# Two gathers of 4 KB for each expert row of 8 KB, in a two-layer trunk on eight cores

### Which function is being tuned?

```python
def peer(h, w_query, sub_keys, u, v):      # u, v: 16384 x 2048 float32
    def block(xt):                         # 128 tokens
        q = (xt @ w_query).reshape(PEER_TOKEN_BLOCK, PEER_HEADS, 2, PEER_HALF)
        sc = jnp.einsum('thpd,pnd->thpn', q, sub_keys)
        s_top, i_top = lax.top_k(sc, PEER_TOPK)
        ...
        g = jax.nn.softmax(s_fin, axis=-1)
        ue = u[experts]
        ve = v[experts]
        a = jax.nn.gelu(jnp.einsum('thkd,td->thk', ue, xt))
        return jnp.einsum('thk,thkd->td', g * a, ve)
...
for layer in range(DEPTH):
    h = h + attention(rms_norm(h, norm[layer]), ...)       # differential, then sliding window
    h = h + peer(rms_norm(h, ffn_norm[layer]), ...)
```

### What does the change do?

The tables are seen as 32768 rows of 1024 values. Each slot's expert number is first kept as a float and then turned into two indices, 2e and 2e+1. Each gather of 128 rows of 8 KB becomes two gathers of 128 rows of 4 KB into the two halves of the same buffer; the consumer waits for both. Ring, order and products stay.

```diff
+PARTS = 2
+PART = UNIT // PARTS
...
-                idx=sb("idx" + tag, [P, slots], U32, c=c), ua=sb("ua" + tag, [P, slots], c=c),
+                ids=sb("ids" + tag, [P, slots], c=c), idx=sb("idx" + tag, [P, PARTS, slots], U32, c=c), ua=sb("ua" + tag, [P, slots], c=c),
...
         def wait_landed(eng, unit):
-            eng.wait_ge(landing(unit), 16 * LANDING[unit])
+            parts = 1 if RING_ORDER[unit][0] in PIECE0 else PARTS
+            eng.wait_ge(landing(unit), 16 * parts * LANDING[unit])
...
-                    last = nc.vector.scalar_tensor_tensor(out=b["idx"][part, slots], in0=b["sel"][part, 0, head, ranks],
+                    last = nc.vector.scalar_tensor_tensor(out=b["ids"][part, slots], in0=b["sel"][part, 0, head, ranks],
                                                           scalar=float(NKEYS), in1=b["sel"][part, 1, head, ranks],
                                                           op0=ALU.mult, op1=ALU.add)
+                mark(last)
+                v.wait_ge(dve_step, marked())
+                for part in range(PARTS):
+                    last = nc.vector.tensor_scalar(b["idx"][:, part, slots], b["ids"][:, slots], float(PARTS), float(part), ALU.mult, ALU.add)
                 last.then_inc(idx_ready, 1)
...
-                g.indirect_dma_start(raw[:, unit % RING, :], None, d[kind + str(layer)],
-                                     bass.IndirectOffsetOnAxis(ap=peers[layer]["idx"][:, k:k + 1], axis=0)).then_inc(landing(unit), 16)
+                for part in range(PARTS):
+                    g.indirect_dma_start(raw[:, unit % RING, part * PART:(part + 1) * PART], None, d[kind + str(layer)],
+                                         bass.IndirectOffsetOnAxis(ap=peers[layer]["idx"][:, part, k:k + 1], axis=0)).then_inc(landing(unit), 16)
...
-        shared[f"u{n}"] = x["peer_u"][n]
-        shared[f"v{n}"] = x["peer_v"][n]
+        shared[f"u{n}"] = x["peer_u"][n].reshape(-1, PART)
+        shared[f"v{n}"] = x["peer_v"][n].reshape(-1, PART)
```

### What did one profiled run look like?

The page is one execution under the profiler, slowest core; times in us unless marked ns, Lnnn a source line. Parts: engine busy times, 40 slices in busy tenths (PEclk is TensorE's granted clock), DMA queues, the critical chain, the costliest instruction groups (busy, mean ns, idle before and its releaser), DMA issues.

```text
span 1678.3 us, 11244 instructions; the slowest of 8 cores (1651.8 to 1678.3 us)
## 1 busy us (share of the span) xinstructions
PE 1231.2 (73%) x3784; PEld 715.0 (43%) x3784; DVE 937.5 (56%) x1455; ACT 480.4 (29%) x804; POOL 452.2 (27%) x378
## 2 busy tenths in 40 slices
PE   5999996899665766675676576576668879837677
PEld 3788885577422222232232232232226657612232
DVE  4955547798865665433333333333327778785532
ACT  4734442677412011100000000000016767521100
POOL 1000025000334433533433443443400000224441
PEclk9888897999878887977887888787899999957889
DMA  9984463289699999999999999999997869579997
GB/s 295 301 298 168 161 184 107 102 273 339 229 332 341 337 339 340 331 342 337 339 338 335 341 336 340 338 339 335 342 332 242 286 211 323 168 272 329 343 334 256
DMA packets 69096, 488.13 MB, mean 291 GB/s; under 512 B 8240, under 2 KB 8384, under 8 KB 10416
## 3 DMA queue, kind: packets, MB, share of 16 engines
q0 software_dynamic: 48976, 346.58, 61.2%
q1 hardware_dynamic: 20064, 140.85, 25.0%
HBM read 486.34 MB, written 1.05 MB: 290 GB/s over the span
## 4 chain that ended last, share of the span: by engine, by line
PE 37%; DMA 36%; DVE 11%; issue 9%; ACT 4%; POOL 2%; SPq 1%; another core or an unknown queue 1%; DVEq 0%; ACTq 0%
DMA raw<-in_u,idx 31%; PE ps L990 15%; PE ps L373 7%; PE ps L374 6%; PE ps L375 6%; DVE wlo L318 4%; DMA raw<-in_qkv 3%; POOL raw L925 2%; DMA raw<-in_v,idx 2%; ACT whi L311 2%; DVE raw L944 1%; ACT diag L967 1%; DVE s_sb L626 0%; PE ps L797 0%
## 5 line engine op out<-in xcount | busy, mean ns | idle before, releaser
L990 PE MATMUL ps<-raw,diag 128*128 128x512 f32 x1280 | 649.4, 668 | 359.4 <-ACT diag L967 339.6
L944 DVE CUSTOM_DVE_ANT_0 raw<-raw,xg 128x2048 f32<-128x2048 f32 x160 | 366.6, 2291 | 491.4 <-DMA raw<-in_u,idx 491.2
L990 PEld LDWEIGHTS ps<-raw,diag 128*128 128x128 f32 x1280 | 269.7, 216 | 737.9 <-issue 411.7
L318 DVE TENSOR_TENSOR wlo<-raw,whi 128x1024 fp32r<-128x1024 f32 x264 | 336.5, 1289 | 150.1 <-ACT whi L311 148.4
L925 POOL DMA_INDIRECT raw<-in_v,idx x160 | 223.3, 1396 | 513.2 <-PE ps L990 482.3
L311 ACT ACTIVATE whi<-raw 128x1024 fp32r<-128x1024 f32 x264 | 277.1, 1057 | 212.8 <-PE ps L375 203.4
L373 PE MATMUL ps<-whi,hT 128*128 128x512 f32 x656 | 281.0, 428 | 47.9 <-DVE wlo L318 44.7
L374 PE MATMUL ps<-wlo,hT 128*128 128x512 f32 x656 | 269.4, 411 | 0.0
L375 PE MATMUL ps<-whi,hT 128*128 128x512 f32 x656 | 269.1, 410 | 0.0
L925 POOL DMA_INDIRECT raw<-in_u,idx x160 | 184.0, 1150 | 296.5 <-DVE idx L891 238.8
L373 PEld LDWEIGHTS ps<-whi,hT 128*128 128x128 f32 x656 | 130.8, 199 | 99.3 <-DVE wlo L318 50.7
(11 more groups left out here) (177 smaller groups left out, 581.4 us busy)
## 6 DMA issues: line engine op xcount, KB each, us to landing
raw<-in_qkv SPq DMA_DIRECT2D x48, 1024.0 KB, 19.4
raw<-in_o SPq DMA_DIRECT2D x32, 1024.0 KB, 6.1
raw<-in_pq SPq DMA_DIRECT2D x32, 1024.0 KB, 8.0
raw<-in_bq SPq DMA_DIRECT2D x16, 1024.0 KB, 6.4
raw<-bias_rows POOLq DMA_DIRECT2D x32, 128.0 KB, 3.2
raw<-in_kv SPq DMA_DIRECT2D x4, 1024.0 KB, 13.9
raw<-in_u,idx POOLq DMA_INDIRECT x160, 12.9
raw<-in_v,idx POOLq DMA_INDIRECT x160, 16.8
```

Of the source, the lines that this page charges most:

```text
L318: nc.vector.tensor_tensor(wlo[:, s % SPLITS, :], piece_raw(name, n), whi[:, s % SPLITS, :].bitcast(F32), ALU.subtract).then_inc(lo_done, 1)
L944: nc.vector.tensor_tensor_reduce(out=rows, in0=rows, in1=xg[:, :], scale=1.0, scalar=0.0, op0=ALU.mult, op1=ALU.add, accum_out=b["ua"][:, ...
L990: last = nc.tensor.matmul(ps[:, q, :], peers[layer]["diag"][:, k % G, :], raw[:, unit % RING, q * NB:(q + 1) * NB], start=(k == 0), stop=( ...
```

### What were the times without the change?

| | before |
|---|---|
| time, median of 3 | 1689.97 us (1665.03 to 1691.85) |
| span of the profiled execution, slowest core | 1678.3 us (cores 1651.8 to 1678.3) |
| PE busy | 1231.2 us, 73% |
| VectorE (DVE) busy | 937.5 us, 56% |
| ScalarE (ACT) busy | 480.4 us, 29% |
| GpSimd (POOL) busy | 452.2 us, 27% |
| DMA | 488.13 MB, mean 291 GB/s |
| gathers of in_u and in_v | 160 and 160, 12.9 and 16.8 us from issue to landing |
| chain that ended last | DMA raw<-in_u,idx 31% of the span, PE L990 15% |

### Faster or slower?

New time over old: 1.0266, so slower.

| | before | after |
|---|---|---|
| time, median of 3 | 1689.97 us | 1711.13 us (1703.84 to 1747.28) |
| ratio after to before | 1 | 1.0266, 95% interval 1.0197 to 1.0334 |
| span of the profiled execution | 1678.3 us | 1709.3 us (cores 1686.5 to 1709.3) |
| GpSimd (POOL) busy | 452.2 us | 891.4 us |
| DMA packets, bytes | 69096, 488.13 MB | 115179, 488.17 MB |

A forecast was written before the change was run, and what follows sets the result against it. The prediction took the DMA engines to bound the expert gathers (0.99 busy, 337 GB/s), with GpSimd taking over: 0.9 us a cycle over 40 cycles, 1690 + 36 = 1726 us, a little for packets, 1728 us; range 1680 to 1805 us.

The forecast's parts named there:

- GpSimd becomes a limit: Expert gathers: sixteen gathers, 19.4 us, plus 6.4 us of waits make 25.8 us of GpSimd per four slots, against 24.9 us now.
- the idle time: GpSimd in the expert gathers: idle about 10.7 us per four-slot cycle, paying for nearly all of the second gather.
- That GpSimd takes over from the DMA engines, with the packets adding only a little: Expert gathers: GpSimd exceeds the DMA's 24.9 us by 0.9 us a cycle, 36 us over 40; packets raise 1726 to 1728 us.
- Gathers wait for VectorE's product: Expert gathers: one meeting a VectorE operation of 2.2 to 2.3 us takes 1.6 us more; four per cycle, 6.4 us.
- The way to no loss: Expert gathers: excess stays about 0.7 us per slot, GpSimd needs 22.2 us a cycle, under DMA's 24.9 us; time stays 1690 us.
- The index operations: VectorE: three small added operations per head, worth a few microseconds at most.

### Why was the prediction right, and which step of it failed?

The outcome was as forecast: slower by 2.7% (1.0266, interval 1.0197 to 1.0334), 1711.13 us against a forecast of 1728 us. Like for like the kernel went from 1665.03 us to 1711.13 and 1703.84 us, 39 to 46 us more, where 38 us were forecast. The forecast counted from the old kernel's median of 1690 us, which is 25 us above 1665.03 us; with a rise up to 8 us larger than forecast, that leaves the 17 us by which 1728 us lie above 1711.13 us. That the rise was met so closely is in part luck, as the failed step below shows.

**The main cause.** Gathering each expert row as two rows of 4 KB lowers the rate at which the always busy DMA engines deliver: from 338 to 327.5 GB/s (medians of the eight cores between 620 and 1200 us, in the first expert stage). Four slots are 8 buffers of 1.049 MB, so 24.8 us at 338 and 25.6 us at 327.5 GB/s; times 40 such cycles that is 32 us, of the 40 us by which the median core's span grew (1657.6 to 1697.4 us). The slowest cores' spans differ by 31 us (1678.3 and 1709.3 us). That the DMA work is the cause is shown by taking the other limit away: with VectorE's product cut to 128 of 2048 columns, in both the old and the changed kernel, GpSimd's gathers take 0.94 to 0.95 us, GpSimd is waiting for buffers for 145.5 of 580 us in the changed kernel, and the changed kernel is still 2.7% slower than the old one by medians (1710.65 and 1665.03 us) and 3.2% by the ratios (1.0296 / 0.9973), with 328 against 338 GB/s. It is the rows' size rather than the number of gathers: with as many gathers, but each of 64 rows of 8 KB into every second partition, all eight cores moved 336 or 337 GB/s between 620 and 1140 us. That kernel was still 1.7% slower than the old one, mainly by its cores 0 and 1, which dropped to 290 and 292 GB/s after 1140 us; it also fetched the rows of 64 tokens twice, so that it is the size is less firmly shown than that it is the DMA work.

**GpSimd becomes a limit: right.** The forecast for GpSimd was 19.4 us for sixteen gathers and 6.4 us for waits beside VectorE's products, 25.8 us for four slots. Measured: 358 gathers in 580 us on the slowest core, 25.9 us for sixteen; the gathers' mean of 1.32 us is 0.38 us over the 0.94 us of a gather alone, so 6.0 us for sixteen. GpSimd's waits for buffers in these 580 us fell from 313.1 to 1.8 us. (The 313.1 us are 13.4 us for four slots, more than the 10.7 us of one wait that the forecast took for the idle time; the sum did not use it.) And this limit is real by itself: the old kernel with its 8 KB packets, and GpSimd filled up to 25.3 us for four slots with work that moves nothing by DMA, took 1696.5 and 1703.4 us against 1678.06 us. With GpSimd at 18.7 us it lost at most 0.5% (1667.6 and 1671.4 against 1663.85 us).

**That GpSimd takes over from the DMA engines, with the packets adding only a little: this is the step that failed.** The forecast had the DMA engines at their old 24.9 us for four slots and gave 36 us of the loss to GpSimd alone; a cost of the half-sized packets it had no row for, and it added 2 us for it. The DMA engines' own time grew to 25.6 us (328 GB/s, with the product cut short), about the same as GpSimd's 25.3 to 26.0 us on the eight cores. Without GpSimd's part the loss was as large, so the two do not add. The total came out right by luck, because both rose to nearly the same height. On cores 2 and 6, the slowest, the changed kernel moved 322 and 323 GB/s, less than the 326 to 329 GB/s with the product cut short; there GpSimd's 26.0 and 25.9 us may have set the last of the time, which was not separated.

The Trainium skill, "DMA: Bandwidth & Descriptors", section "Why small descriptors are slow (HBM only)", names a fixed cost of about 3 cycles for each packet beside one cycle for each 32 bytes. By that section of the Trainium skill a packet of 4 KB would cost 131 cycles and one of 8 KB 259, so an estimate of 1.2% more for the same bytes. The direction agrees with the trace, but the rate fell by 3% (338 to 328 GB/s), and the measurement decides.

**Gathers wait for VectorE's product: right.** A gather takes 0.94 us alone and up to 3.1 us beside a product of 2.29 us; with the product at 0.29 us the longest gather between 620 and 1200 us takes 1.28 us on the slowest core. The Trainium skill, "GPSIMD Engine Reference", section "8. Key points", says that GpSimd shares its SBUF interfaces with VectorE and contends with instructions that have two SBUF inputs; the product is one, and the trace agrees.

**The way to no loss did not come.** It needed the time that gathers lose beside VectorE's products to stay at 0.7 us for each slot, as it was; a slot now has four gathers, and it rose to 4 x 0.38 = 1.5 us. With nearly all of it taken away by the short product, the kernel was still 2.7 to 3.2% slower.

**The index operations: right.** VectorE's added index operations were to cost a few microseconds at most. Alone, with one gather of 8 KB rows kept, they gave 0.9986 (0.9955 to 1.0017) of the old time.

### What carries over to other kernels?

Where DMA engines are busy all the time, the slack of the engine that issues is not free room to cut transfers finer: halving 8 KB rows to 4 KB cost 3% of the rate with bytes and order unchanged. Nor does a busy share near 1 show that the DMA engines set the pace: it was 0.99 also where GpSimd did, filled up to 25.3 us for four slots. Before doubling the instructions of a queue, put its time for one round of the loop beside the DMA's, with the waits beside other engines in it (here 25.9 us and 25.6 us), take the larger and do not add. To tell which of two close limits costs the time, lift one of them in both kernels and compare. A whole time can hide such a comparison, as it is that of one core in one stretch; compare the rate by core and by stretch too.

### What did the runs show of the hardware beyond that?

- Where the rows of a gather land can matter far more than its size. Two gathers of 64 rows of 8 KB, one into the lower and one into the upper 64 partitions, moved 232 GB/s on the slowest core (up to 276 on the others) with the DMA engines shown fully busy (1.02), and the kernel took 2135.14 us, 1.2807 (1.2765 to 1.2848) of the old; the same gathers into the even and the odd partitions moved 336 or 337 GB/s on all eight cores until 1140 us. The two kernels differ also in the product's length, which left the old kernel's rate as it was (338 GB/s both ways). The inner cause was not looked into.
- A gather's time on GpSimd hardly depends on its rows: 0.94 us for 128 and 0.88 us for 64 (medians). Two gathers of half the height cost GpSimd nearly twice one.
- A fill on GpSimd wasn't held up by VectorE's product as gathers are: 0.85 us on average for 880 bytes in each partition beside the full product, and 0.84 us in single ones of the timeline.
- The cost of 4 KB packets can be put as an estimate, if it is even over the engines: 1.049 MB take 3.10 us at 338 and 3.20 us at 328 GB/s, 0.10 us more for 128 more packets, 8 on each of the 16 engines, so about 12 ns for each.
